# Attention turned sooner and output gates multiplied in ahead of the norm factors, in two mixers

## The diff under test

On TensorE the first transposes of attention come behind `sums(0)`, and the recurrence's first transposes come in the middle of `out(0, 1)`; the recurrence's transposes go to other banks and signal in pairs. On ScalarE `weights(2)` comes ahead of `scores(3)`, `attention_turned(0)` ahead of `decays(2)`, and the split of unit 14 behind `sums(1)`. On VectorE the gates are multiplied in by `gated(z)` in two parts, into a buffer of their own; `close` multiplies by the factors alone, in one instruction a block; a head's denominator takes three small operations where it took four. POOL computes the recurrence's factors in two pairs of instructions instead of four pairs.

```diff
--- before.py
+++ after.py
@@ -375,6 +375,7 @@
         mx.R2 = al(256)
         mx.YD = al(1024).rearrange("p (b n) -> p b n", b=2)
         mx.YM = mx.QK.rearrange("p c n -> p (c n)")[:, 0:1024].rearrange("p (b n) -> p b n", b=2)
+        mx.YS = mx.DQ.rearrange("p h n -> p (h n)").rearrange("p (b n) -> p b n", b=2)
 
         mx.E = [mx.G4[:, 0:384], mx.G4[:, 512:896]]
         mx.SSD, mx.RSD, mx.SSM, mx.RSM = (SM[:, 80 + 8 * z:88 + 8 * z] for z in range(4))
@@ -542,9 +543,9 @@
                     for z in range(2):
                         inverse_rms(mx.RSD[:, 4 * z:4 * z + 4], mx.SSD[:, 4 * z:4 * z + 4], 128, (s_ysq, 8 * l + 4 * z + 4),
                                     1.0 - lam_init(l), s_yrs)
-                    for h in range(4):
-                        inverse_rms(mx.RSM[:, 2 * h:2 * h + 2], mx.SSM[:, 2 * h:2 * h + 2], 128,
-                                    (s_nsq, 8 * l + 2 * h + 2), 1.0, s_nrs)
+                    for z in range(2):
+                        inverse_rms(mx.RSM[:, 4 * z:4 * z + 4], mx.SSM[:, 4 * z:4 * z + 4], 128,
+                                    (s_nsq, 8 * l + 4 * z + 4), 1.0, s_nrs)
                 for b in range(2):
                     inverse_rms_of_halves(SM[:, 6 + b:7 + b], (SM[:, 4 + b:5 + b], SM[:, 26 + b:27 + b]),
                                           post_place(stage)[2] ** -2.0, (s_psq, 4 * j + 2 * b + 2), s_prs)
@@ -1289,11 +1290,13 @@
 
             def turn_recurrence(b):
 
-                pe.wait_ge(s_ymn, 8 * l + 4 * b + 4)
-                pe.wait_ge(s_mem, 4 * l + 4)
+                pe.wait_ge(s_ymn, 2 * l + b + 1)
+                pe.wait_ge(*((s_ym, 4 * l + 4) if b else (s_mem, 4 * l + 4)))
                 for i in range(4):
-                    t = pe.transpose(PS[:, 6 + b, i * 128:i * 128 + 128], mx.YM[:, b, i * 128:i * 128 + 128], ident)
-                t.then_inc(s_yt, 1)
+                    t = pe.transpose(PS[:, 6 - 2 * b + i // 2, (i % 2) * 128:(i % 2) * 128 + 128],
+                                     mx.YM[:, b, i * 128:i * 128 + 128], ident)
+                    if i % 2:
+                        t.then_inc(s_yt, 1)
 
             def out(k, b, done=None, before=None):
 
@@ -1351,18 +1354,17 @@
             gate_rows(1, 0)
             decays(1)
             sums(0)
+            turn_attention(0)
             gate_rows(1, 1)
             decays(2)
             sums(1)
-            turn_attention(0)
             turn_attention(1)
             decays(3)
             out(0, 0)
             sums(2)
             sums(3)
             out(1, 0)
-            out(0, 1, s_unit)
-            turn_recurrence(0)
+            out(0, 1, s_unit, lambda: turn_recurrence(0))
             turn_recurrence(1)
             out(2, 0)
             out(3, 0, s_half)
@@ -1789,7 +1791,7 @@
                                (s_ysq, 8 * l + 2 * h + b + 1))
 
                 def attention_turned(z):
-                    ac.wait_ge(s_yt, 4 * l + z + 1)
+                    ac.wait_ge(s_yt, 6 * l + z + 1)
 
                     ac.wait_ge(s_unit, u0 + 11)
                     for i in range(2):
@@ -1798,9 +1800,10 @@
                                       scale=ve(f"yg{l}")[:, c:c + 1]).then_inc(s_oh, 1)
 
                 def recurrence_turned(b):
-                    ac.wait_ge(s_yt, 4 * l + 3 + b)
                     for i in range(4):
-                        ac.activation(HTH[:, b, 4 + i, :], PS[:, 6 + b, i * 128:i * 128 + 128], ACT.Copy,
+                        if i % 2 == 0:
+                            ac.wait_ge(s_yt, 6 * l + 2 + 2 * b + i // 2 + 1)
+                        ac.activation(HTH[:, b, 4 + i, :], PS[:, 6 - 2 * b + i // 2, (i % 2) * 128:(i % 2) * 128 + 128], ACT.Copy,
                                       scale=ve(f"yg{l}")[:, 4 + i:5 + i]).then_inc(s_oh, 1)
 
                 def decays(h):
@@ -1858,8 +1861,8 @@
                 column(1)
                 outs(1)
                 column(2)
+                weights(2)
                 scores(3)
-                weights(2)
                 probs(3)
                 column(3)
                 outs(2)
@@ -1874,11 +1877,11 @@
                 hi(u0 + 13)
                 decays(1)
                 sums(0)
-                hi(u0 + 14)
+                attention_turned(0)
                 decays(2)
-                attention_turned(0)
                 attention_turned(1)
                 sums(1)
+                hi(u0 + 14)
                 decays(3)
                 ac.wait_ge(s_unit, u0 + 12)
                 for b in range(2):
@@ -2496,9 +2499,9 @@
                                                 ALU.subtract).then_inc(s_ol, 1)
 
                 def recurrence_turned(b):
-                    dv.wait_ge(s_oh, 8 + 12 * l + 4 * b + 8)
                     for i in range(4):
-                        dv.scalar_tensor_tensor(HTL[:, b, 4 + i, :], PS[:, 6 + b, i * 128:i * 128 + 128],
+                        dv.wait_ge(s_oh, 8 + 12 * l + 4 + 4 * b + (i | 1) + 1)
+                        dv.scalar_tensor_tensor(HTL[:, b, 4 + i, :], PS[:, 6 - 2 * b + i // 2, (i % 2) * 128:(i % 2) * 128 + 128],
                                                 ve(f"yg{l}")[:, 4 + i:5 + i], HTH[:, b, 4 + i, :].bitcast(F32), ALU.mult,
                                                 ALU.subtract).then_inc(s_ol, 1)
 
@@ -2525,25 +2528,31 @@
                     o = PS[:, 4 + h % 2, 0:258].rearrange("p (b n) -> p b n", b=2)
                     dn = SM[:, 64 + 2 * h:66 + 2 * h]
                     dv.wait_ge(s_ms, 4 * l + h + 1)
-                    dv.tensor_scalar(dn, o[:, :, 128], -1.0, None, ALU.mult).then_inc(own.up(), 1)
+                    dv.scalar_tensor_tensor(dn, o[:, :, 128], -1.0, mx.NT[:, :, h], ALU.mult, ALU.max).then_inc(own.up(), 1)
                     settle()
                     dv.tensor_tensor(dn, dn, o[:, :, 128], ALU.max).then_inc(own.up(), 1)
-                    settle()
-                    dv.tensor_tensor(dn, dn, mx.NT[:, :, h], ALU.max).then_inc(own.up(), 1)
                     settle()
                     dv.reciprocal(dn, dn).then_inc(own.up(), 1)
                     settle()
                     dv.tensor_tensor(mx.YM[:, :, h * 128:h * 128 + 128], o[:, :, 0:128],
                                      dn.unsqueeze(2).to_broadcast([128, 2, 128]), ALU.mult).then_inc(s_ym, 1)
 
+                def gated(z):
+
+                    dv.wait_ge(s_so, 2 * l + 2)
+                    dv.wait_ge(s_ym, 4 * l + 2 * z + 2)
+                    a = 256 * z
+                    dv.tensor_tensor(mx.YS[:, :, a:a + 256], mx.YM[:, :, a:a + 256], mx.SO[:, :, a:a + 256],
+                                     ALU.mult).then_inc(own.up(), 1)
+
                 def close(b):
 
-                    dv.wait_ge(s_nrs, 4 * l + 4)
-                    dv.wait_ge(s_so, 2 * l + b + 1)
-                    for h in range(4):
-                        y = mx.YM[:, b, h * 128:h * 128 + 128]
-                        dv.scalar_tensor_tensor(y, y, mx.RSM[:, 2 * h + b:2 * h + b + 1], mx.SO[:, b, h * 128:h * 128 + 128],
-                                                ALU.mult, ALU.mult).then_inc(s_ymn, 1)
+                    dv.wait_ge(s_nrs, 2 * l + 2)
+                    settle()
+                    rs = mx.RSM.rearrange("p (h b) -> p b h", b=2)[:, b, :]
+                    dv.tensor_tensor(mx.YM[:, b, :].rearrange("p (h n) -> p h n", h=4),
+                                     mx.YS[:, b, :].rearrange("p (h n) -> p h n", h=4),
+                                     rs.unsqueeze(2).to_broadcast([128, 4, 128]), ALU.mult).then_inc(s_ymn, 1)
                 lv = mx.LR.rearrange("p (a k n) -> p a k n", a=2, k=2)
                 dv.wait_ge(s_lam_in, 16 * l + 16)
                 dv.tensor_tensor(lv[:, :, 0, :], lv[:, :, 0, :], lv[:, :, 1, :], ALU.mult).then_inc(own.up(), 1)
@@ -2615,16 +2624,18 @@
                 sums(0)
                 decayed(1)
                 attention_normed(1)
+                attention_turned(0)
                 decays(2)
                 sums(1)
                 decayed(2)
-                attention_turned(0)
                 attention_turned(1)
                 decays(3)
                 decayed(3)
                 lo(u0 + 14)
+                gated(0)
                 sums(2)
                 sums(3)
+                gated(1)
                 close(0)
                 close(1)
                 recurrence_turned(0)
```

## What the kernel has to compute

```python
def _mixer(h, w_in, w_out, lam_vecs, subln_g, lam_init, conv_w, conv_b, gate_b, ml_norm_g):
    proj = (h @ w_in).astype(jnp.float32)
    da_q, da_k, da_v, ml_qk, ml_v, ml_o, ml_g = jnp.split(proj, SPLIT_IDX, axis=-1)
    y_da = _diff_attention(da_q, da_k, da_v, lam_vecs, subln_g, lam_init)
    y_ml = _mlstm(ml_qk, ml_v, ml_o, ml_g, conv_w, conv_b, gate_b, ml_norm_g)
    y = jnp.concatenate([y_da, y_ml], axis=-1).astype(h.dtype)
    return y @ w_out

# _diff_attention, 4 heads of 128:
    a = p[:, :, 0] - lam * p[:, :, 1]
    return jnp.einsum('bhqk,bhkd->bhqd', a, v)
    ...
    o = _rmsnorm(o, subln_g) * (1.0 - lam_init)

# _mlstm, 4 heads of 128:
    w = jnp.exp(D - m[..., None]) * jnp.einsum('bhcjd,bhcsd->bhcjs', q, k)
    ...
    h = num / jnp.maximum(jnp.abs(den), jnp.exp(-m))[..., None]
    h = h.transpose(0, 2, 3, 1, 4).reshape(B, S, ML_HEADS, ML_V_DIM)
    h = _rmsnorm(h, norm_g).reshape(B, S, ML_WIDTH)
    return jax.nn.sigmoid(o) * h
```

## Baseline

| | |
|---|---|
| time, median of 3 runs (us) | 2088.09 (2087.33 to 2088.58) |
| profiled execution, its own time (us) | 2086.97 |
| its span in the profile (us) | 2085.2 |
| mean granted TensorE clock | 0.984 of full speed |
| TensorE busy (us) | 1946.6 (93%) |
| VectorE busy (us) | 877.5 (42%) |
| ScalarE busy (us) | 671.0 (32%) |
| POOL busy (us) | 62.9 (3%) |

### One profiled run, no edit

One profiled execution on the slowest core, in us unless ns is written; L12 is line 12 of the kernel. 1 busy time (PEld: TensorE's weight loads), 2 busy tenths in 40 slices (PEclk: granted clock), 3 DMA queues, 4 the chain that ended last, 5 costly groups with the idle time before them and its releaser, 6 DMA issues. The chain is left out here.

```text
span 2085.2 us, 36442 instructions
## 1 busy us (share of the span) xinstructions
PE 1946.6 (93%) x16108; PEld 1376.0 (66%) x16108; DVE 877.5 (42%) x1407; ACT 671.0 (32%) x1136; POOL 62.9 (3%) x103
## 2 busy tenths in 40 slices
PE   6998899887989999898879999999999999999998
PEld 6444344445875444444458888878888888877887
DVE  4011111104651111111146665876665665786663
ACT  2000000003430000000044556665555554566552
POOL 0000000000000000000020000010000000011000
PEclk9999999999999999999999999999999999999999
DMA  9999999997569999999965554336555555324551
GB/s 382 425 427 426 427 426 427 426 427 323 225 242 399 426 427 426 427 426 427 426 283 219 197 182 175 129 111 224 190 182 185 205 189 182 142 105 189 185 198 62
DMA packets 57339, 599.41 MB, mean 287 GB/s; under 512 B 6608, under 2 KB 7120, under 8 KB 10320
## 3 DMA queue, kind: packets, MB, share of 16 engines
q1 hardware_dynamic: 56016, 593.52, 70.6%
q10 hardware_dynamic: 1152, 3.41, 0.5%
HBM read 595.86 MB, written 1.05 MB: 286 GB/s over the span
## 5 line engine op out<-in xcount | busy, mean ns | idle before, releaser
L1921 DVE TENSOR_TENSOR SPLIT<-RING,SPLIT 128x2048 fp32r<-128x2048 f32 (+2 forms) x178 | 398.8, 2255 | 141.3 <-ACT SPLIT L1402 141.1
L705 PE MATMUL PS<-RING,WK 128*32 128x512 f32 x800 | 362.7, 607 | 48.8 <-DMA RING<-in_w_down 27.2
L1071 PE MATMUL PS<-HTB,SPLIT 128*128 128x512 f32 x1152 | 402.8, 396 | 0.0
L1402 ACT ACTIVATE SPLIT<-RING 128x2048 fp32r<-128x2048 f32 (+2 forms) x178 | 332.7, 1887 | 44.1 <-DMA RING<-in_units 44.1
L1072 PE MATMUL PS<-HTB,SPLIT 128*128 128x256 f32 x1152 | 320.4, 278 | 0.0
L705 PEld LDWEIGHTS PS<-RING,WK 128*32 128x32 f32 x800 | 85.6, 112 | 289.2 <-issue 255.7
L1071 PEld LDWEIGHTS PS<-HTB,SPLIT 128*128 128x128 f32 x1152 | 216.2, 188 | 50.9
L1548 ACT ACTIVATE WK<-PS 128x128 f32<-128x128 f32 x64 | 17.7, 277 | 718.4 <-PE PS L675 718.4
L1072 PEld LDWEIGHTS PS<-HTB,SPLIT 128*128 128x128 f32 x1152 | 216.7, 188 | 0.2
L675 PE MATMUL PS<-RING,WK 128*32 128x128 f32 x6272 | 203.5, 275 | 11.9 <-issue 11.0
L675 PEld LDWEIGHTS PS<-RING,WK 128*32 128x32 f32 x6272 | 178.0, 110 | 35.8 <-issue 31.9
(11 more groups left out here) (327 smaller groups left out, 2304.1 us busy)
## 6 DMA issues: line engine op xcount, KB each, us to landing
RING<-in_units SPq DMA_DIRECT2D x171, 1024.0 KB, 4.8
RING<-in_w_up SPq DMA_DIRECT2D x54, 2048.0 KB, 37.5
RING<-in_w_down SPq DMA_DIRECT2D x52, 2048.0 KB, 34.7
RING<-in_w_gate SPq DMA_DIRECT2D x44, 2048.0 KB, 34.6
WK<-in_w_gate SPq DMA_DIRECT2D x20, 2048.0 KB, 36.6
WK<-in_w_up SPq DMA_DIRECT2D x10, 2048.0 KB, 40.3
WK<-in_w_down SPq DMA_DIRECT2D x10, 2048.0 KB, 33.1
RING<-in_units SPq DMA_DIRECT2D x4, 768.0 KB, 15.9
```

Of the source, the lines that this page charges most:

```text
L705: t = pe.matmul(PS[32 * i:32 * i + 32, 4 + h, :], mo.HE[:, pb, 32 * f:32 * f + 32], v[:, c, 512 * h:512 * h + 512], start=f == 0, stop=f == 3)
L1071: pe.matmul(out.rearrange("p (z b n) -> p z b n", z=2, b=2), wh, HTB[:, :, :, c, :], start=start, stop=False)
L1402: ac.activation(unit_part(u, 0), loaded(u), ACT.Copy).then_inc(s_hi, 1)
L1921: dv.tensor_tensor(unit_part(u, 1), loaded(u), unit_part(u, 0).bitcast(F32), ALU.subtract).then_inc(s_lo, 1)
```

## Measured

About level: a run takes 0.15% less time than it did.

| | before | after |
|---|---|---|
| time, median of 21 runs each (us) | 2087.10 (2083.74 to 2090.83) | 2084.39 (2081.70 to 2089.15) |
| ratio of the times, 95% interval | | 0.9985 (0.9979 to 0.9991) |
| profiled execution: its own time, its span (us) | 2086.97, 2085.2 | 2082.70, 2080.3 |
| TensorE busy (us) | 1946.6 | 1949.8 |
| VectorE busy (us) | 877.5 | 877.2 |

What follows compares the result with a forecast made beforehand. TensorE's four waits, 5.9 us, bounded the gain; the chain through the recurrence's closing sets the time. 0.45 us from the closing, half of a 0.6 us wait and finer waits: about 1 us a mixer, 2086.1 us, range 2083.4 to 2088.6.

Steps and rivals of the forecast that it cites:

- The earlier copy saves half of its 0.6 us wait: ScalarE's earlier copy of the transposed attention weights, at the mixer's end: may save half of TensorE's 0.6 us wait.
- Attention turned sooner gives nothing in itself: Takes most of the 1.2 us wait ahead of the first output product, but TensorE then waits for the recurrence's closing.
- Wider closing products close the first block 0.45 us sooner: VectorE's closing: eight products (2.19 us) become two wide ones of perhaps 0.65 us; first block closed 0.45 us sooner.
- two things at nothing net: Gate product against dropped small operations and an earlier decay; POOL's wider last power against saved queueing: each about cancels.
- Six matmuls of an output product are worth the same ahead of or behind the recurrence's first transposes: Block 0's transposes stand six matmuls (1.4 us) earlier; the third output product still begins 2.5 us after the closing.
- finer waits: A little gain from finer waits, with the closing and copy terms making about 1 us a mixer.
- the forecast bound: TensorE's four waits at the mixers' ends, 2.5, 1.3, 1.3 and 0.8 us over both: 5.9 us at most.
- The feared way to a slower kernel: VectorE stalls before the last two sums, waiting for both gate blocks; 1 us lost in each mixer, 2090.1 us.

## Looking back

### Why the prediction's total was right, and two of its steps were not

The time was forecast at 2086.1 us from 2088.1, a gain of 2.0 us and most likely too small to count; the medians gave 2.7 us (ratio 0.9985, 0.9979 to 0.9991), and the two mixers 2.1 us in the profiled executions. The terms inside were partly wrong and made up for each other, so that the total came out this close is in part luck. All figures here are for the first mixer at full clock, per stretch from one stage's turn of the tokens to the next; it shrank from 113.50 to 112.44 us.

**The main cause is the order of the work ahead of the closing, above all ScalarE's copy of the transposed attention weights ahead of the exponentials, which brings TensorE to the recurrence sooner.** With that copy put back the stretch took 113.00 us, so it carries 0.56 of the 1.06 us. With both changes of order alone (the copy, and attention turned and split sooner) and the old closing, the stretch took 112.71 us, 0.79 us less than before. The new closing is worth nearly as much, 0.67 us, but the new place of the recurrence's transposes takes 0.40 us of it back.

- **The earlier copy saves half of its 0.6 us wait: too small.** TensorE reached the first decay 0.86 us sooner, more than the wait that the trace showed there, and 0.54 us of it passed through; most of the rest went into a new wait of 0.29 us for ScalarE just behind. With the copy put back VectorE waited 0.97 us for the second head's sums, and with it 0.44 us. This term was the mis-sized one: 0.56 us measured where 0.3 were given.
- **Attention turned sooner gives nothing in itself: right, beside the rest.** With only this undone the stretch took 112.57 us, 0.13 us more. Of the wait of 1.2 us ahead of the first output product it takes 0.8, as forecast, and TensorE waits for the closing instead.
- **Wider closing products close the first block 0.45 us sooner: wrong.** The first block was closed 97.46 us into the stretch with the old closing and the new orders, and 97.47 us with the whole change. The closing's first half did get shorter (1.10 to 0.65 us), but it began 0.46 us later, at 96.82 instead of 96.36 us. The prediction set two things at nothing net. The gate products, against the small operations saved, were nearly that: POOL's last power began 0.14 us later. But that power took 1.01 us on four columns against 0.70 on two, 0.31 us, and saved no queueing in return, since the old one for the last head had begun without a queue. Together they ate the 0.45 us. What the new closing gives is behind that point: with the transposes in their old place, the rest of the stretch took 14.55 us with it and 15.25 without. In the traces TensorE begins the second block's transposes 0.69 us behind the first block's closing instead of 1.14, as the second block too is closed by one wide product, and the third output product 1.04 us behind those transposes instead of 1.32, where the transposes signal in pairs. No run undoes one of these two alone.
- **Six matmuls of an output product are worth the same ahead of or behind the recurrence's first transposes, 2.5 us from closing to the third output product: wrong.** It was 2.35 us after the change, near the forecast (the six matmuls took 1.47 us; the 0.77 us for three that 1.4 was read from make 1.5). What failed is that the old place would keep the same distance: with the transposes put back behind all of the output product it was 1.73 us, and the stretch took 112.04 us. The place cost 0.40 us. Ahead of the transposes, the six matmuls fill a wait for the closing that stood at 1.75 us; behind them they are work on the chain. The prediction kept the old distance of 2.5 us, in which the old closing's slow second block was hidden.

In one sum: orders 0.79, new closing 0.67, place of the transposes -0.40, together 1.06 us. These are steps from kernel to kernel in this order, so they add up by construction; the old closing with the transposes in their new place was not run. The forecast for the same was 0.3, 0.45, nothing, and about 0.25 of finer waits. Each figure leans on one profiled execution of a kernel. Where the clock held in both mixers they agree within 0.05 us; the kernel with the orders alone, on which 0.79 and 0.67 rest, had full clock in one mixer only.

The gain stayed far below the forecast bound, the 5.9 us of waits. Three of the four vanished and the fourth shrank to 0.9 us over both mixers, but 4.7 us of others came up: TensorE was ready for the recurrence's first transposes 2.4 us sooner, 1.4 of them by the six matmuls moved behind, while the first block was closed only 0.74 us sooner. The bound itself is not safe, as the listed waits fell by 0.3 us in all where the stretches fell by 2.1; TensorE's busy time in them fell by 1.75 us with the same matmuls.

The feared way to a slower kernel, VectorE stalled for the sigmoid gates, did not come: ScalarE had made both at 1363.63 us of the span, and the first gate product began at 1364.48 without a wait.

Gaps taken off the busiest engine can come back at the next meeting with the engine that is truly late.

On the wide product, the Trainium skill's VectorE: DVE Perf Modes, in the section on the TRN2 errata, says that each instruction pays a fixed extra time which one large tile pays once, and gives (N+151)/0.96 ns for a float32 `tensor_tensor` add, 691 ns at 512. This trace agrees, with multiplications: the gate product took 0.69 us, and eight products of 128 columns (gate and factor in one) took 2.19 us where two of 512 (factor alone) took 1.29.

### What to carry to other kernels

Read a chain to the point where the late engine picks its work up, and count what stands ahead of that point as well as what gets shorter: here one wider small step on the path of the last head (POOL's power on four columns instead of two) cost 0.31 of the 0.45 us that the last step was shortened by. Work that is independent of a wait belongs ahead of it, so ask of each transposition into the middle of a product which side of the wait the rest of the product ends up on. When gains are of 1 us in 2,000 and runs differ by 7 us, compare stretches between two fixed instructions of the trace, and look at the granted clock of each before pricing a term.

### What the runs showed of the hardware that was not expected

TensorE's granted clock fell for a few microseconds at the mixer's end in some kernels and not in others. It did in both mixers of both profiles of the kernel with only the copy moved, in the second mixer of the changed kernel with attention's order undone, and in the second mixer of the kernel with the new orders and the old closing; and in no mixer of the kernel before, of the changed one, of the one with the copy undone or with the transposes put back. Each time it fell within about a microsecond of the first output product, behind a run of short matmuls with waits between them: ahead of that product 1.23 us with the copy alone and 1.15 with attention's order undone, but 0.45 us with the new orders and the old closing. The clock then stood at 0.50 to 0.51 of full speed over a slice, that is 1.2 in place of 2.4 GHz. In the kernel with the new orders and the old closing, the mixer with the fall took 1.27 us more than the one without, which is more than the whole change brought a mixer. With attention's order undone it took only 0.34 us more, as TensorE's wait for the closing shrank from 1.51 to 0.27 us. The kernel before has the same wait of 1.2 us and kept its clock, so the wait alone does not decide it; what does was not found.

The Trainium skill's TensorE: Matmul & The Clock Gate, in the section on what's actually happening, has the clock at just these two levels, set by how busy the array has lately been. The traces agree on the levels: matmuls of 512 columns took 0.63 us at the one and 0.39 at the other.
